# The last two weight units multiplied unsplit, and the last additions reordered

### Which function is being tuned?

```python
def rms_norm(x, g):
    y = x * lax.rsqrt(jnp.mean(x * x, axis=-1, keepdims=True) + EPS)
    return y * g

def swiglu(h, w_gate, w_up, w_down):          # (512,1024)x(1024,2816), then x(2816,1024)
    return (jax.nn.silu(h @ w_gate) * (h @ w_up)) @ w_down

for l in range(2):
    x = x + 0.5 * swiglu(rms_norm(x, ffn1_norm[l]), ffn1_w_gate[l], ffn1_w_up[l], ffn1_w_down[l])
    x = x + mixer(rms_norm(x, mix_norm[l]))   # attention and pooling for l = 0, gated convolution for l = 1
    x = x + 0.5 * swiglu(rms_norm(x, ffn2_norm[l]), ffn2_w_gate[l], ffn2_w_up[l], ffn2_w_down[l])
```

### What does the change do?

The last two of the weight units are loaded singly, each with its own semaphore, and join the set WHOLE. Their product takes the 64 tokens' float32 values from the buffer that held them before their split, and comes after the other units of the second half. ScalarE copies the second half's low rows two units earlier. VectorE adds the low rows before the high rows; it does this for the first half after the split of the third unit of the second half and before the remaining splits, and the store of the first half can follow it there. For the second half the low rows are added ahead of the wait for the last product.

```diff
--- before.py
+++ after.py
@@ -95,6 +95,8 @@
 
 WHOLE = {U_EVEN_OUT, U_EVEN_OUT + 1}
 WHOLE |= {U_FFN[2] + u for u in (1, 3, 4, 9, 17, 25, 33)}
+LAST = 2
+WHOLE |= set(range(UNITS - LAST, UNITS))
 
 
 N_NORMS = 6
@@ -378,10 +380,16 @@
              "conv_ready factor_ps factor_ready pair_gate pair_up pair_ps pair_silu pair_new pair_hi "
              "pair_ready pair_low step pool_step").split())
 
+        def single(u):
+
+            return u < len(FIRST_KS) or u >= UNITS - LAST
+
         def landed(u):
 
             slot = raw_slot[u]
-            return raw_in[slot if u < len(FIRST_KS) else slot - slot % 2], 16 * (raw_use[u] + 1)
+            if slot % 2 and single(u):
+                return raw_in[slot], 16 * sum(single(v) and raw_slot[v] == slot for v in range(u + 1))
+            return raw_in[slot - slot % 2], 16 * (raw_use[u] + 1)
 
         def raw_unit(u):
             slot = raw_slot[u]
@@ -440,7 +448,7 @@
             def load(u):
                 sp.dma_start(raw_unit(u), stream[u // 2, :, u % 2 * UNIT:(u % 2 + 1) * UNIT]).then_inc(raw_in[raw_slot[u]], 16)
 
-            def load_pair(u):
+            def wait_pair(u):
                 for before in slot_before[u:u + 2]:
                     if before in WHOLE:
                         sp.wait_ge(w_used, before + 1)
@@ -452,6 +460,10 @@
                         sp.wait_ge(w_used, U_V + (slot - RAW) // 2 + 1)
                     else:
                         sp.wait_ge(o_ps, HEADS)
+
+            def load_pair(u):
+                wait_pair(u)
+                slot = raw_slot[u]
                 both = raw[:, slot:slot + 2, :] if slot < RAW else raw_more[:, slot - RAW:slot - RAW + 2, :]
                 sp.dma_start(both.rearrange("p a n -> p (a n)"), stream[u // 2, :, 0:2 * UNIT]).then_inc(raw_in[slot], 16)
 
@@ -469,8 +481,11 @@
                              (windows, windows_in), (pool_w[:, :, :], w_pool), (halo[:, :], halo_in),
                              (pairs[:, :], pairs_in[:, 0:OWN]), (repeat[:, :], pairs_in[0:OWN, OWN:])):
                 sp.dma_start(dst, src).then_inc(consts_in, 16)
-            for u in range(len(FIRST_KS), UNITS, 2):
+            for u in range(len(FIRST_KS), UNITS - LAST, 2):
                 load_pair(u)
+            wait_pair(UNITS - LAST)
+            for u in range(UNITS - LAST, UNITS):
+                load(u)
             for n in range(HALVES):
                 sp.wait_ge(tok_new, 2 * 4 + n + 1)
                 sp.dma_start(out[:, n * CHUNK:(n + 1) * CHUNK],
@@ -535,9 +550,10 @@
                 else:
                     pe.wait_ge(lo_done, split_count[u])
 
-            def whole_product(dst, k, rows, u, i, width, begin, end):
-
-                return pe.matmul(dst, g32[:, k, 0:rows], raw_unit(u)[:, i * width:(i + 1) * width], start=begin, stop=end)
+            def whole_product(dst, tokens, u, i, width, begin, end, closed=False):
+
+                return pe.matmul(dst, tokens, raw_unit(u)[:, i * width:(i + 1) * width], start=begin, stop=end,
+                                 skip_group_check=closed)
 
             def tile_product(dst, u, i, moving_hi, moving_lo, begin, end):
 
@@ -553,21 +569,32 @@
                 pe.matmul(dst, tokens_hi, lo, start=False, stop=False)
                 return pe.matmul(dst, tokens_lo, hi, start=False, stop=end)
 
-            def pair_units(bank, tokens, u, ks, n_k, width=CHUNK):
+            def normed(k):
+
+                return g32[:, k, 0:OWN]
+
+            def last_hidden(k):
+
+                at = k // 4 % 2 * CHUNK // 2 + k % 4 * OWN
+                return square_tok[:, 1, at:at + OWN]
+
+            def pair_units(bank, tokens, u, ks, n_k, width=CHUNK, whole=normed, last_k=None):
 
 
                 per_unit = UNIT // width
                 dst = ps[:, bank, 0:width]
+                last_k = n_k - 1 if last_k is None else last_k
                 for j, k in enumerate(range(*ks)):
                     if j % per_unit == 0:
                         wait_unit(u)
                     if u in WHOLE:
-                        done = whole_product(ps[0:OWN, bank, 0:width], k, OWN, u, j % per_unit, width, False, False)
+                        done = whole_product(ps[0:OWN, bank, 0:width], whole(k), u, j % per_unit, width, False, False,
+                                             k > last_k)
                     else:
                         hi, lo = (w[:, j % per_unit * width:(j % per_unit + 1) * width] for w in split_unit(u))
                         both = tokens[:, k, :, :].rearrange("p a n -> p (a n)")
                         pe.matmul(dst, both, hi, start=k == 0, stop=False)
-                        done = pe.matmul(dst, both, lo, start=False, stop=k == n_k - 1)
+                        done = pe.matmul(dst, both, lo, start=False, stop=k == last_k)
                     if j % per_unit == per_unit - 1:
                         done.then_inc(w_used, 1)
                         u += 1
@@ -582,7 +609,7 @@
                         wait_unit(u)
                     dst, begin, end = ps[0:rows, bank, 0:width], k == first_k, k == last_k
                     if u in WHOLE:
-                        done = whole_product(dst, k, rows, u, j % per_unit, width, begin, end)
+                        done = whole_product(dst, g32[:, k, 0:rows], u, j % per_unit, width, begin, end)
                     else:
                         done = row_product(dst, tokens[:, k, 0, 0:rows], tokens[:, k, 1, 0:rows], u, j % per_unit,
                                            width, begin, end)
@@ -866,7 +893,8 @@
                         add_pairs(last)
                 pe.wait_ge(pair_ready, last + 1)
                 u = pair_units(RES_BANKS[0], hs_pairs, u, (4 * last, FT), FT)
-                pair_units(RES_BANKS[1], hs_pairs, u, (0, FT), FT)
+                pair_units(RES_BANKS[1], hs_pairs, u, (0, FT), FT, whole=last_hidden,
+                           last_k=FT - 1 - LAST * UNIT // CHUNK)
 
             def transpose_heads(i):
                 pe.wait_ge(o_normed, i + 1)
@@ -1198,7 +1226,7 @@
                 ahead(down + 4)
                 round_pairs(len(CHUNKS) - 1)
                 for n in range(HALVES):
-                    end = turn_end(4, n)
+                    end = turn_end(4, n) - n * LAST
                     ahead(end - LAG)
                     act.wait_ge(w_used, end)
                     act.activation(act_tok[0:OWN, n, :], ps[OWN:2 * OWN, RES_BANKS[n], :], ACT.Copy,
@@ -1545,15 +1573,14 @@
                     multiply(c)
                     ahead(UNITS, end + 2)
                     rest_of_pairs(c)
-                ahead(UNITS)
                 for n in range(HALVES):
                     half = slice(n * CHUNK, (n + 1) * CHUNK)
+                    ahead(UNITS, turn_end(4, n) + LEAD)
+                    dve.wait_ge(pair_low, n + 1)
+                    then(dve.tensor_tensor(x_tok[0:OWN, half], x_tok[0:OWN, half], act_tok[0:OWN, n, :], ALU.add))
                     dve.wait_ge(w_used, turn_end(4, n))
-                    then(dve.scalar_tensor_tensor(x_tok[0:OWN, half], ps[0:OWN, RES_BANKS[n], :], 0.5,
-                                                  x_tok[0:OWN, half], ALU.mult, ALU.add))
-                    dve.wait_ge(pair_low, n + 1)
-                    dve.tensor_tensor(x_tok[0:OWN, half], x_tok[0:OWN, half], act_tok[0:OWN, n, :],
-                                      ALU.add).then_inc(tok_new, 1)
+                    dve.scalar_tensor_tensor(x_tok[0:OWN, half], ps[0:OWN, RES_BANKS[n], :], 0.5, x_tok[0:OWN, half],
+                                             ALU.mult, ALU.add).then_inc(tok_new, 1)
 
             turn(0, U_EVEN_OUT + 7, U_FFN[0], 1.0)
             ffn(0, 0)
```

### What does the profiler show before the change?

One profiled execution on the slowest core, in us unless ns is written; L12 is line 12 of the kernel. 1 busy time (PEld: TensorE's weight loads), 2 busy tenths in 40 slices (PEclk: granted clock), 3 DMA queues, 4 the chain that ended last, 5 costly groups with the idle time before them and its releaser, 6 DMA issues.

```text
span 790.3 us, 9175 instructions; the slowest of 8 cores (785.3 to 790.4 us)
## 1 busy us (share of the span) xinstructions
PE 770.6 (98%) x3520; PEld 566.9 (72%) x3520; DVE 535.9 (68%) x608; ACT 418.1 (53%) x529; POOL 50.7 (6%) x52
## 2 busy tenths in 40 slices
PE   7999999999999999999999989999999999999986
PEld 6888888888888888888876556675556755547764
DVE  4465444554545535446666698998888989988877
ACT  5441222322313223235575688787787778767775
POOL 2500000000000000003250110000100001000000
PEclk8999999999999999999999999999999999999999
DMA  8993232232323223231456399999999999999994
GB/s 232 338 335 118 79 109 104 94 119 61 107 100 107 107 76 112 79 107 54 160 197 219 135 314 337 340 338 342 328 336 339 341 337 330 340 340 343 329 336 159
DMA packets 25440, 171.46 MB, mean 217 GB/s; under 512 B 3231, under 2 KB 3570, under 8 KB 5172
## 3 DMA queue, kind: packets, MB, share of 16 engines
q1 hardware_dynamic: 25108, 170.56, 64.0%
q10 hardware_dynamic: 288, 0.30, 0.3%
HBM read 170.59 MB, written 0.26 MB: 216 GB/s over the span
## 4 chain that ended last, share of the span: by engine, by line
PE 75%; DVE 11%; DMA 9%; ACT 2%; issue 1%; POOL 0%; ACTq 0%; DVEq 0%; POOLq 0%
PE ps L546 15%; PE ps L547 15%; PE ps L545 15%; PE ps L552 10%; PE ps L553 10%; PE ps L554 10%; DMA raw<-stream 8%; DVE wlo L1277 4%; DVE split_more L1277 3%; DMA x<-x_in 1%; DVE gx L1285 1%; ACT gx L998 1%; DVE x L1350 1%; PE ps L811 0%; DVE mx L1395 0%
## 5 line engine op out<-in xcount | busy, mean ns | idle before, releaser
L943 ACT ACTIVATE whi<-raw 128x1024 fp32r<-128x1024 f32 x171 | 176.6, 1056 | 246.0 <-PE ps L547 226.3
L1277 DVE TENSOR_TENSOR wlo<-raw,whi 128x1024 fp32r<-128x1024 f32 x171 | 208.9, 1245 | 20.5 <-ACT whi L943 20.5
L545 PE MATMUL ps<-gx,whi 128*128 128x512 f32 x348 | 135.9, 391 | 0.0
L547 PE MATMUL ps<-gx,wlo 128*128 128x512 f32 x348 | 135.4, 389 | 0.0
L546 PE MATMUL ps<-gx,whi 128*128 128x512 f32 x348 | 135.4, 389 | 0.0
L1277 DVE TENSOR_TENSOR split_more<-raw,split_more 128x1024 fp32r<-128x1024 f32 x65 | 77.2, 1216 | 0.6 <-ACT split_more L943 0.4
L545 PEld LDWEIGHTS ps<-gx,whi 128*128 128x128 f32 x348 | 65.5, 188 | 13.9 <-issue 0.2
L546 PEld LDWEIGHTS ps<-gx,whi 128*128 128x128 f32 x348 | 65.3, 188 | 13.8 <-issue 0.2
L547 PEld LDWEIGHTS ps<-gx,wlo 128*128 128x128 f32 x348 | 65.3, 188 | 13.5
L943 ACT ACTIVATE split_more<-raw 128x1024 fp32r<-128x1024 f32 x65 | 66.5, 1051 | 5.6 <-DMA raw<-stream 2.7
L545 PE MATMUL ps<-h,whi 128*128 128x512 f32 x176 | 68.5, 389 | 0.0
(11 more groups left out here) (220 smaller groups left out, 1236.4 us busy)
## 6 DMA issues: line engine op xcount, KB each, us to landing
raw<-stream SPq DMA_DIRECT2D x119, 1024.0 KB, 17.6
raw_more<-stream SPq DMA_DIRECT2D x39, 1024.0 KB, 24.4
raw<-stream SPq DMA_DIRECT2D x3, 512.0 KB, 11.8
x<-x_in SPq DMA_DIRECT2D x3, 512.0 KB, 13.7
raw<-stream SPq DMA_DIRECT2D x2, 256.0 KB, 5.1
x<-x_in ACTq DMA_DIRECT2D x1, 256.0 KB, 7.7
x<-x_in SPq DMA_DIRECT2D x1, 256.0 KB, 8.7
pool_w<-w_pool SPq DMA_DIRECT2D x1, 256.0 KB
```

The lines of the kernel that those rows point to most:

```text
L545: pe.matmul(dst, hi, moving_hi, start=begin, stop=False)
L547: return pe.matmul(dst, lo, moving_hi, start=False, stop=end)
L943: act.activation(split_unit(u)[0], raw_unit(u), ACT.Copy).then_inc(hi_done, 1)
L1277: dve.tensor_tensor(lo, raw_unit(u), hi, ALU.subtract).then_inc(lo_done, 1)
```

### How fast was the old version?

| | before |
|---|---|
| median of 3 runs | 788.06 us (786.75 to 790.32) |
| profiled execution | 792.46 us, span 790.3 us |
| spans of the cores | 785.3 to 790.4 us |
| busy share of the span | TensorE 98%, weight loads 72%, VectorE 68%, ScalarE 53%, GpSimd 6% |
| HBM read | 170.59 MB per core, 216 GB/s over the span |
| loads of two units | 1024.0 KB each, median 17.6 us from issue to landing |

### What was predicted before the run?

The prediction took VectorE's splits to bound the last 15 us. Last split 784.7, its unit 0.92, two whole units 3.72 and one addition 0.68 gave 790.0 us against 787.72, range 787.0 to 793.2.

### Faster or slower?

Change in run time: +0.41%.

| | before | changed |
|---|---|---|
| median | 787.53 us (13 runs) | 791.31 us (13 runs) |
| ratio, 95% interval | 1 | 1.0041 [1.0032, 1.0051] |
| profiled execution | 792.46 us, span 790.3 us | 792.67 us, span 790.6 us |
| spans of the cores | 785.3 to 790.4 us | 782.4 to 790.6 us |

The changed kernel is slower by 0.41%, some 3.2 us. The profiled execution of before took longer (792.46 us) than any that the ratio rests on (at most 790.32), so its span cannot be set against the one after; what can be compared is how long the last stage takes.

A forecast was written before the change was run, and what follows sets the result against it.

The forecast's parts named there:

- The main cause: Before the last six splits: VectorE waits for low rows until 776.03, adds until 777.4, then splits until 784.7 us.
- The sum of the last stage: At the end: last split 784.7, its unit 0.92, two whole units 3.72, one addition 0.68, hence 790.0 against 787.72 us.
- The unsplit product's price: TensorE at the end: a whole unit costs 1.86 us, a split one four times 0.23; two whole units 3.72.
- bound by VectorE's splits: Last 15 us of the kernel before: VectorE splits almost without pause from 777.8 to 785.04 and TensorE waits for each split.
- The step that was too small is the clock: Main risk above: the new pause of some 2.5 us could bring a clock dip into the whole units, costing 2 to 4 us more.
- Single loads do not matter: Last two units' loads: their later landing should not matter, as TensorE comes to them long after 781.6 us.

### Why was the prediction right in direction and too small in size?

The prediction said that the change makes a small loss, 790.0 us from 788.06 (a ratio of 1.0025), most likely inside half a per cent. Measured were 791.31 us from 787.53, ratio 1.0041 [1.0032, 1.0051]: slower, inside half a per cent and inside the forecast range of 787.0 to 793.2 us. The loss was 0.41% where 0.25% was forecast. Step by step:

- **The main cause was named.** VectorE works in program order. The prediction said that the first half's additions, put ahead of six splits, would wait there for low rows that ScalarE copies only after two roundings, and hold the splits back. Traces: VectorE idle for 1.71 us, then two additions of 0.68 us, so that the six splits begin 3.98 us after the rounding of their first pair instead of 1.53. With the additions put back behind all splits, and all else of the change kept, the ratio was 1.0010 [1.0001, 1.0019] on a second chip, where the changed kernel had 1.0041 in the main comparison and 1.0047 on a third chip. With the additions two splits later, when the low rows are there, it was 1.0018 [1.0008, 1.0027].
- **The sum of the last stage held on cores at the full clock.** The last stage is counted from the start of ScalarE's rounding of the first pair of those six splits to the end of the core's span. The prediction had the last split end 11.3 us after that start, TensorE's last matmul at 15.9 us, and the last addition at 16.6 us. With the 2.7 us from there to the end of the span that makes 19.3 us. On a core of the changed kernel that kept the full clock the split ended at 10.9 us, TensorE at 15.7, and the span at 19.2: the six splits took 6.9 us back to back, 1.15 each and not 1.22, and there the sum was some 0.4 us too long. The kernel before had 16.6 to 17.9 us on its longest cores.
- **The unsplit product's price was sized right, 3.72 us foreseen and 3.59 us measured,** but what it does was seen only in part. With the additions behind the splits the rest of the change still cost 0.10%, and the place of the additions by itself, in the kernel before, also cost only 0.10% [1.0002, 1.0019]. Together they cost 0.41 to 0.47%. The prediction took the end of the kernel before as bound by VectorE's splits. That was true in part: its last splits also waited for their loads (on one of its longest cores VectorE stood idle for 1.53 us ahead of the fifth of the last eight), and most of a delay of the earlier splits disappears in such waits. With eight splits to go TensorE also has time to catch up: with the additions moved alone, one core had the lower clock behind its pause and still a last stage of 17.9 us, as a core with the full clock had. Once the last two units are not split, TensorE's 3.59 us stand directly behind its work on the last split unit, and what VectorE or TensorE is late there moves the end. This is how the traces read; no run tests by itself why the two parts cost more together than their sum. The Trainium skill says in "FP8 and Floating Point Precision", section "TensorE Precision Notes", that true float32 takes four passes through the array, and the trace agrees: the four float32 products of two whole units took 3.59 us, 0.90 each, which is 3.9 times the 0.23 us of a matmul of a rounded part with as many columns.
- **The step that was too small is the clock.** The prediction priced the drop of the granted clock at 2 to 4 us but held it for a risk above the likeliest case. It is in the likeliest case: behind a 3.05 us pause of TensorE the slowest core had a granted clock of 0.50, the level of 1.2 GHz, and a matmul every 0.43 us instead of 0.23 until about 780.5 us. There TensorE and not VectorE set the pace, and the last stage took 20.7 us. Price, measured on one chip where the kernel before took 792.51 us: 796.22 us as changed, 794.79 us with twelve useless matmuls in the pause, ratios 1.0047 [1.0034, 1.0060] and 1.0030 [1.0019, 1.0041], and the last stage of the slowest core 20.6 and 19.2 us. That is 1.4 us, below the range that the prediction gave for a dip that reaches the whole units: the clock had come back before they began. That the time still fell into the forecast range is owed to the width of the range; the sum itself left this term at nothing. The Trainium skill, "TensorE: Matmul & The Clock Gate", section "What's actually happening", says that a gate grants the array half or all of its 2.4 GHz by how busy it has been lately. The trace agrees: behind the pause the clock was 0.50 in whole stretches of two us, from 782 us on it was 1.00, and where the pause was filled it stayed at 1.00.
- **Single loads do not matter,** said the prediction, and no loss was seen with them alone in the kernel before: 804.18 us against 804.87 on one chip. In the trace of the changed kernel all loads were done by 778 us, and TensorE came to the two whole units at 783.41. The run was not repeated on another chip.

So the main cause of the measured 0.41% is the place of the first half's additions ahead of six splits, on which about 0.3% depend (the ratio was 1.0010 without it); of that, some 0.17% came through the lowered clock behind TensorE's pause, and the rest directly through the late splits, for which the unsplit product left no slack. The shares come from ratios taken on different chips, each uncertain by 0.1%. That most of the loss hangs on the place of the additions, and that filling the pause gives a part of it back, is shown; the exact shares are not.

### What carries over to other kernels?

Work moved ahead on an engine that runs in program order costs its own time plus the wait for its latest input, and both fall on everything behind it; look up when that input is ready before choosing the place. Whether such a delay shows depends on the slack behind it, and a second part of the same change can take that slack away, so two parts that cost 0.1% each can cost 0.4% together. A new pause of some 3 us in TensorE deserves a price in the likeliest case, not only among the risks: here it was 1.4 us on the slowest core.

### What did the runs show of the hardware?

A pause of the same length at the same place of the same program left different clocks on different cores of one execution. In one execution of the changed kernel TensorE waited 2.75 us for the first split behind the additions on core 0 and on core 1. Core 0 kept 1.00 in the four us behind that pause and had a last stage (from the rounding of the first pair of those splits to the end) of 19.2 us; core 1 had a mean of 0.64 and a last stage of 19.9 us. Core 7 (0.63) and core 3 (0.50) fell too, after only 2.33 and 2.59 us, and core 3 had the longest last stage, 21.0 us. With twelve matmuls in the pause, whose result nothing reads, all eight cores had a last stage of 19.1 or 19.2 us. As the slowest core sets the time, a drop that only some cores take still shows in it.
